# The first mixer of a four-layer model: squares on VectorE, separate waits for the decay inputs, and an earlier third mix and fifth split

**Profiler page.** The page is one execution under the profiler, slowest core; times in us unless marked ns, Lnnn a source line. Parts: engine busy times, 40 slices in busy tenths (PEclk is TensorE's granted clock), DMA queues, the critical chain, the costliest instruction groups (busy, mean ns, idle before and its releaser), DMA issues.

```text
span 2012.7 us, 28040 instructions
## 1 busy us (share of the span) xinstructions
PE 1900.4 (94%) x11211; PEld 1649.6 (82%) x11211; DVE 1460.4 (73%) x1506; ACT 1137.2 (57%) x1208; POOL 39.3 (2%) x84
## 2 busy tenths in 40 slices
PE   6869999999999799999999999999999996998997
PEld 6748889999868688888888888888888884987997
DVE  4687656556642688989889888898888985485484
ACT  5441244334343676767767777677767773554552
POOL 0020000000011000000000000000000000010010
PEclk9999999999978799999999999999999997999999
DMA  7200035554411598889889898898998984333331
GB/s 315 84 0 1 2 147 178 181 186 168 147 42 43 221 367 349 354 342 373 349 350 354 346 371 349 346 358 334 374 357 341 364 338 188 128 124 126 131 121 42
DMA packets 63776, 467.44 MB, mean 232 GB/s; under 512 B 7200, under 2 KB 7328, under 8 KB 7328
## 3 DMA queue, kind: packets, MB, share of 16 engines
q1 hardware_dynamic: 63648, 465.66, 59.6%
HBM read 464.58 MB, written 1.05 MB: 231 GB/s over the span
## 4 chain that ended last, share of the span: by engine, by line
PE 86%; DVE 7%; ACT 4%; issue 2%; POOL 0%; DMA 0%; SPq 0%; DVEq 0%; ACTq 0%
PE bank L538 84%; PE bank L548 2%; DVE split_ring L1867 2%; ACT arena L1326 1%; ACT split_ring L1326 1%; ACT L1326 1%; ACT late_high L1326 0%; DVE squares L1853 0%; DVE ycat L1851 0%; DVE moe_pair_low L2431 0%; ACT operand_high L1326 0%; DVE arena L1905 0%; POOL arena L2641 0%; ACT squares L1326 0%; DVE arena L1906 0%
## 5 line engine op out<-in xcount | busy, mean ns | idle before, releaser
L2431 DVE TENSOR_TENSOR moe_pair_low<-weight_ring,moe_pair_high 128x2048 fp32r<-128x2048 f32 x225 | 507.1, 2287 | 15.1 <-ACT moe_pair_high L1326 14.4
L1326 ACT ACTIVATE moe_pair_high<-weight_ring 128x2048 fp32r<-128x2048 f32 x225 | 426.9, 1916 | 40.0 <-DMA weight_ring<-w_dram 39.2
L538 PE MATMUL bank<-moe_pair_high,operand_high 128*128 128x512 f32 x896 | 354.6, 396 | 7.7 <-DVE operand_low L2438 6.6
L538 PE MATMUL bank<-moe_pair_high,operand_low 128*128 128x512 f32 x896 | 353.0, 394 | 0.0
L538 PE MATMUL bank<-moe_pair_low,operand_high 128*128 128x512 f32 x896 | 350.7, 391 | 0.0
L538 PE MATMUL bank<-operand_high,split_ring 128*128 128x256 f32 x1536 | 330.7, 288 | 15.1 <-DVE split_ring L1867 8.2
L1326 ACT ACTIVATE arena<-bank 128x256 f32<-128x256 f32 (+4 forms) x223 | 98.4, 449 | 414.5 <-PE bank L538 386.9
L538 PEld LDWEIGHTS bank<-operand_high,split_ring 128*128 128x128 f32 x1536 | 259.0, 194 | 18.7 <-DVE split_ring L1867 9.7
L538 PEld LDWEIGHTS bank<-moe_pair_high,operand_high 128*128 128x128 f32 x896 | 169.0, 189 | 43.5 <-issue 6.8
L538 PEld LDWEIGHTS bank<-moe_pair_high,operand_low 128*128 128x128 f32 x896 | 168.8, 188 | 38.2
L538 PEld LDWEIGHTS bank<-moe_pair_low,operand_high 128*128 128x128 f32 x896 | 169.2, 189 | 36.7
(11 more groups left out here) (301 smaller groups left out, 3190.9 us busy)
## 6 DMA issues: line engine op xcount, KB each, us to landing
weight_ring<-w_dram SPq DMA_DIRECT2D x381, 1024.0 KB, 6.9
arena<-w_dram SPq DMA_DIRECT2D x55, 1024.0 KB, 4.8
constants<-const_dram SPq DMA_DIRECT2D x1, 3124.0 KB, 17.9
parameters<-param_dram SPq DMA_DIRECT2D x1, 2896.5 KB, 24.3
hT<-x_dram SPq DMA_DIRECT2D x1, 1024.0 KB, 4.8
out_dram<-squares SPq DMA_DIRECT2D x1, 1024.0 KB, 3.9
constants<-const_dram SPq DMA_DIRECT2D x1, 128.0 KB, 4.6
parameters<-param_dram SPq DMA_DIRECT2D x1, 54.5 KB, 4.5
```

Of the source, the lines that this page charges most:

```text
L538: return pe.matmul(out, lhsT, rhs, start=start, stop=stop, skip_group_check=True)
L1326: return act.activation(out, in_, f, **kw)
L2431: tt(low_, raw_, high_.bitcast(F32), ALU.subtract).then_inc(moe_split, 1)
```

**Timings so far.**

- time, median of 3 runs: 2012.79 us (2010.97 to 2016.02)
- profiled execution: 2014.47 us, span 2012.7 us
- TensorE matmul busy: 1900.4 us, 94%
- VectorE busy: 1460.4 us, 73%
- ScalarE busy: 1137.2 us, 57%
- mean granted TensorE clock: 0.959
- the chain that ended last: PE 86%, DVE 7%, ACT 4%, issue 2%

**Task.**

```python
def rmsnorm(x, g, eps=NORM_EPS):
    xf = x.astype(jnp.float32)
    xf = xf * lax.rsqrt(jnp.mean(xf * xf, axis=-1, keepdims=True) + eps)
    return (xf * g.astype(jnp.float32)).astype(x.dtype)

def even_layer(h, ...):
    u = rmsnorm(h, norm_mix)
    proj = u @ w_in                                   # 256 x 1024 @ 1024 x 2208
    rw_cols, mla_cols = proj[..., :RW_COLS], proj[..., RW_COLS:]
    rw_prev = jnp.pad(rw_cols[:, :-1], ((0, 0), (1, 0), (0, 0)))
    rw_cols = rw_cols + shift_mu * (rw_prev - rw_cols)    # the mix: r, k, v, w_down, a_down, g_down
    y_a = rwkv7_time_mix(*split_cols(rw_cols, RW_SIZES), ...)
    y_b = mla_attention(*split_cols(mla_cols, MLA_SIZES), ...)
    h = h + jnp.concatenate([y_a, y_b], axis=-1) @ w_out
    return h + swiglu(rmsnorm(h, norm_ffn), ffn_wg, ffn_wu, ffn_wd)

def rwkv7_time_mix(r, k, v, w_down, a_down, g_down, w0, w2, a0, a2, g2, ...):
    log_w = -jax.nn.softplus(-(w0 + jnp.tanh(w_down) @ w2)) - 0.5
    decay = jnp.exp(-jnp.exp(log_w))
    a = jax.nn.sigmoid(a0 + a_down @ a2)
    g = jax.nn.sigmoid(g_down) @ g2
    ...                                               # kk from k, then a scan over the tokens
```

**Patch.** The residual's transfer gets a semaphore of its own, and VectorE squares the residual as soon as that has landed; before, ScalarE squared it after the high parts. ScalarE makes one small Copy before it waits for its inputs. The low-rank products of the decay and of `a` wait for two of the three activated inputs, the gate's for the third; the copy for `a` goes ahead of Tanh and signals by itself. On VectorE the scaling and mix of the third slot and the split of the fifth slot (`mix_in(2)`, `lo(4)`, `lerped(3, 2)`) go ahead of the decays; on ScalarE `hi(4)` goes ahead of `lerped(3, 2)`.

```diff
-            pe.wait_ge(loaded, 48)
+            pe.wait_ge(loaded, 32)
...
-            pe.wait_ge(S["lora_in"], 2)
-            for w, x in ((Pm("wa2"), lw), (Pm("wa2"), lx), (Pm("g2"), sg)):
+            for w, x, inputs in ((Pm("wa2"), lw, 2), (Pm("wa2"), lx, 2), (Pm("g2"), sg, 3)):
+                pe.wait_ge(S["lora_in"], inputs)
...
-            act.wait_ge(loaded, 48)
+
+            st.lone(a_(tiny[:, 153:154], zcol, ACT.Copy))
+            act.wait_ge(x_landed, 16)
+            act.wait_ge(loaded, 32)
             for n in range(4):
                 h_parts(0, n)
-            for n in range(4):
-                h_squares(0, n, sq_)
             hi(0)
...
             act.wait_ge(S["lerp_out"], 1)
+            st.say(a_(lx[HD:P], rw_dl[HD:P, 0, :], ACT.Copy), "lora_in")
             st.say(a_(lw[0:HD], rw_dl[0:HD, 0, :], ACT.Tanh), "lora_in")
-            st.lone(a_(lx[HD:P], rw_dl[HD:P, 0, :], ACT.Copy))
-            st.settle()
             st.say(a_(sg, rw_dl[:, 1, :], ACT.Sigmoid), "lora_in")
             lerped(2, 1)
...
             hi(3)
+            hi(4)
             lerped(3, 2)
-            hi(4)
...
-            dve.wait_ge(loaded, 48)
+            dve.wait_ge(x_landed, 16)
+            for n in range(4):
+                cols = slice(2 * n * T, (2 * n + 2) * T)
+                st.say(tt(sq_[:, cols], hT_[:, cols], hT_[:, cols], ALU.mult), "sq_piece")
+            dve.wait_ge(loaded, 32)
             for n in range(4):
                 x_lo(0, n)
...
             lerped(2, 1)
+            mix_in(2)
+            lo(4)
+            lerped(3, 2)
             dve.wait_ge(A.freed, done["lora", "w0"])
...
             st.own(tt(cs8, cs8, mid.rearrange("p (n o) -> p n o", o=1).broadcast_to([P, 8, P]), ALU.subtract))
-            mix_in(2)
-            lo(4)
-            lerped(3, 2)
             st.lone(tt(csx, cs, logd, ALU.subtract))
...
-            sp.dma_start(hT_[:, :], x_dram).then_inc(loaded, 16)
+            sp.dma_start(hT_[:, :], x_dram).then_inc(x_landed, 16)
```

More of the change, by code:

```diff
@@ L246, in program @@
         banks = [ctx.enter_context(nc.psum_tensor(f"bank{i}", [P, 512], F32)) for i in range(8)]
+        x_landed = sem("residual_landed")
         loaded = sem("inputs_loaded")
```

**Outcome.** The edit hardly moved the run time (-0.24%).

The changed kernel took 2010.5 us (median of 22 runs, 2002.61 to 2013.27) beside 2014.8 us for the kernel before (22 runs, 2009.41 to 2019.56). The ratio is 0.9976, 95% interval 0.9966 to 0.9986: faster by 4.8 us (2.8 to 6.8), where 8.2 were forecast. (The ratio is not the quotient of the two medians, which lie 4.3 us apart.) The profiled execution of the changed kernel took 2012.26 us, the sixth slowest of its 22 runs, with a span of 2010.4 us.

The account below looks back on a forecast made before the run. Up to 90 us a chain through TensorE, ScalarE and VectorE binds. 3.9 + 5.4 + 1.9 = 11.2 us, less 2.5 given back: 8.7, less a wider ninth-slot wait: about 8.2, so 2004.6 us, range 2002.0 to 2009.0.

Parts of the forecast that it names:

- The start: Before the first projection: squares on VectorE and ScalarE's table loaded ahead bring the first projection 3 us earlier.
- the gate of the parameters: Low-rank products need the second parameter transfer, landing at 28.5 us; they began at 32.40, so gain 3.9 us, no more.
- The step that failed: Low-rank products ahead of the third slot: their start 3.9 us earlier counts in full toward the 11.2 us gain.
- way to fail: Parameters land 4 us later, 5.42 us wait moves to sixth slot, ninth loses clock (1.9 us): 2014.7 us; slower 0.04.
- The moved mix and split: Before the fifth slot: 5.42 us wait goes, the slot gains 1.9 us, decays give back 2.5 before the sixth split.
- The ninth slot's wait: TensorE's wait before the ninth slot grows wider, taking a little off 8.7 us, to about 8.2.

**Why the forecast had the right direction and too much of it.**

The forecast was 8.2 us faster, 2004.6 us with a range up to 2009.0; 4.8 us (2.8 to 6.8) were measured, and 2010.5 us lies outside the range. Part of that distance is the starting point: the forecast counted from the median of three runs, 2012.79 us, and 22 runs of the same kernel gave 2014.8. But the gain itself was some 60% of the one forecast. The main cause is TensorE's clock: it comes to the low-rank products earlier, waits longer for the parameters they need, loses its full clock in that wait, and gives back at half speed what it gained by starting sooner.

**The start, and the gate of the parameters: right as a gate, wrong in what it gives.** Squares on VectorE were to bring the first projection 3 us forward, and brought it from 17.80 to 14.61. The step said further that the low-rank products would begin when the second parameter transfer lands, and so gain 3.9 us. They did begin with it. But it landed at 29.8 us, not at the 28.5 of the one trace read before, so they gained 2.6. It landed at 29.7 with the front of the change alone (all but the moved mix and split) and at 30.1 with the moved mix and split alone, so nothing shows that the change delayed it; the 28.5 was one execution's value, taken for a fixed one.

**The step that failed: those products were priced at their old speed.** By the forecast's own figures the wait ahead of them would have shrunk: TensorE was to be done with the second slot 3 us earlier, at 26.7 us in place of 29.66, and the parameters to land at 28.5. With the landing at 29.8 the wait grew instead, from 2.74 to 3.44 us, and the granted clock behind it was 0.50 to 0.57 from 30 to 36 us, where these products had run at 1.00 before the change. Their 24 instructions took 8.35 us for 5.42, 2.93 more, and the third weight slot began at 37.81 us against 37.47. With zeros multiplied in that wait, and nothing else altered, the clock stayed at 1.00, the instructions took 5.45 us, the third slot began at 34.88, and the whole kernel fell to 0.9950 of the kernel before (0.9933 to 0.9967), against 0.9976 without the zeros (0.9966 to 0.9986). That is some 5 us by the ratios, whose intervals touch; the trace shows 2.93 us of it to come from this wait. The front alone, without the moved mix, had the third slot at 37.79 and the time at 0.9987 (0.9974 to 1.0000). The forecast named a later landing and a clock drop at the ninth slot as its way to fail; it gave no price to a clock drop at the first wait. Up to the scaling of the latents it missed 4.4 us (8.7 forecast, 4.26 in the profiled execution): 2.9 by this step, 1.3 by the landing, 0.2 by the next.

One thing stays open. The kernel before was traced once, with its full clock behind the 2.74 us. With the moved mix and split alone, which leaves everything up to there as it was, the same wait cost the clock and the products took 7.10 us. How often the kernel before pays this as well is not known, and so neither is the cost of the wider wait over all runs.

The Trainium skill, page "TensorE: Matmul & The Clock Gate", section "HAM oscillation — how this bites in real kernels", tells of a kernel whose waits for transfers between bursts of matmuls put the array back to its half rate, so that each burst starts slow. The traces agree: 0.50 behind the 3.4 us wait, 1.00 once it was filled.

**The moved mix and split: right, up to the latents.** The step said that the 5.42 us wait before the fifth slot goes, that the fifth slot gets its full clock back (1.9 us), and that the decays give 2.5 us back ahead of the sixth split: 4.8 us net. From the start of the third slot to the scaling of the latents the kernel before took 25.03 us (37.47 to 62.50). With the whole change it took 20.43 (37.81 to 58.24), with the moved mix alone 20.42 (38.35 to 58.77), with the first wait filled 20.43 (34.88 to 55.31), and with the front alone 25.42 (37.79 to 63.21). So this half is worth 4.6 us against the kernel before, and 5.0 against the front alone. The parts fit too: the wait is gone (the sixth slot waits 0.65 us), and the scaling follows the fifth slot's end by 2.9 us (55.36 to 58.24), where it had followed at once (62.41 to 62.50). Alone, this half gave 0.9977 of the time before (0.9962 to 0.9992), which cannot be told from the whole change's 0.9976. In the one execution of it that was traced, longer stretches further on (the ninth slot, the recurrence) had eaten it by the experts.

**The ninth slot's wait: named, and priced too low.** It was allowed some 0.5 us. It grew from 2.82 to 3.24 us, the clock was 0.50 behind it from 88 to 90 us, and the 96 instructions took 17.86 us for 16.37: 1.49 us. With 13 zero products in that wait (and zeros in the first), they took 16.38.

In the profiled executions the sum is 4.60 less 0.34 less 1.49, or 2.8 us at the ninth slot's end, and 2.3 us over the whole span. The 22 runs say 4.8, so other executions fared better than the profiled one. Four of the 22 took 2002.6 to 2004.7 us, with a mean granted clock of 0.962 to 0.964 where the others had 0.957 to 0.961. That they kept the clock in these two waits would explain at most 2.93 and 1.49 us of the 5.8 to 7.9 by which they lie below the median; no trace of such an execution was taken, so this is not shown.

**What to carry to other kernels.**

Work that is made ready earlier and then waits for a transfer that has not moved gains only up to the landing, and a longer wait of TensorE may take that back at half clock: price the products behind a widened wait at both clocks, and look whether a filler, or an earlier transfer, closes it. A landing or a clock read from a single trace is one value of several; here the landing varied by 1.6 us and the clock behind equal waits by a factor of two. Putting the item that TensorE waits for (the third mix) ahead of work that can wait (the decays) gave a stretch of the same length, 20.42 to 20.43 us, in all four kernels that had it, whatever the clock had done before it.

**What the runs showed of the hardware.**

The length of a wait alone did not decide whether the clock was lost. Behind 2.74 us of waiting ahead of the low-rank products it was 1.00 in the kernel before and 0.50 with the moved mix alone. Behind 2.82 us ahead of the ninth slot it was 1.00 in the kernel before, and with the front alone 0.55 to 0.60, as a row of its stretches and its chain show:

```profile
92.00:94.00 2.00, 2.00 (x11) 0.55 0.00 0
```

```profile
90.77 17.71 PE bank L539 x96
```

Behind the five waits of 3.22 to 3.44 us that the traces have in these two places it was lost each time.

The length of the slow stretch varied too: the 24 low-rank instructions took 5.42, 7.10 and 8.35 us. The Trainium skill, page "TensorE: Matmul & The Clock Gate", section "Part 1: The HAM clock gate (the "warmup" mystery)", says that the monitor runs freely, without regard to where a kernel starts, and that the slow stretch of one kernel therefore differs from run to run. These rows agree: the kernel before and the one with the moved mix alone run the same instructions up to the first of these waits, and left it at two clocks. The monitor itself stands in no row.

The clock differed once more in the recurrence behind the attention, whose instructions are the same in all six kernels. From the first product behind the rotation of the queries to the first split of the recurrence's output it took 128.8 us in the kernel before and 129.0 with the whole change, and 131.3 to 131.4 us in the four experiments. Why the six fall into two such groups is open. Stretches from 20 to 40 us into that part, of the kernel before:

```profile
138.14:148.14 10.00, 7.64 (x64) 1.00 0.00 0
148.14:158.14 10.00, 6.36 (x33) 0.66 0.01 2
```

and of the run with the first wait filled:

```profile
132.36:142.36 10.00, 9.54 (x64) 0.75 0.00 0
142.36:152.36 10.00, 3.99 (x20) 0.59 0.01 2
```

The same 64 instructions kept TensorE busy 7.64 us at a clock of 1.00 and 9.54 us at 0.75. The recurrence, which the change does not touch, differs by 2.3 to 2.6 us between the two groups, half of what the change was worth. Single executions of the kernel before lie up to 10 us apart; that such drops are a reason for it is likely but not shown, as each kernel was traced once.
